# Sample items of differential attention: scaled probabilities and plain transposes in place of a diagonal matmul, member outputs on 128 PSUM rows, and a moved start of the out-projection

## The diff under test

For layer 1's samples VectorE multiplies the whole 128x576 probabilities by reciprocal and member factor, TensorE transposes them as they are (128x128 blocks, the 64 new keys into bank 5), and the values are computed for all 128 rows, so that each member has its own 64 rows in PSUM. ScalarE copies the lower 64 rows to `head_low`, and VectorE adds them to the upper ones. Rows 64 to 127 of the new keys' values and probabilities are zeroed beforehand. The first transposes of `o` stand one item later (`FIRST_T`), and the out-projection's first part stands behind that item's values instead of ahead of its probabilities. Several semaphores for gains become one.

```diff
-FIRST_T = 20
+FIRST_T = 21
...
 # GpSimd
                 pool.memset(o[DEC:P, 2, :], 0.0).then_inc(L["o_zeroed"], 1)
+                pool.memset(v_new[DEC:P, 2, :], 0.0).then_inc(L["o_zeroed"], 1)
...
 # ScalarE
-                    bank, q = ps[:, dT_bank(l, j), :], (DEC if l == 0 else P)
+                    bank = ps[:, dT_bank(l, j), :]
...
-                        A_(dT[:, j % 2, 0:4 * q], bank[:, 0:4 * q], ACT.Copy)
-                        A_(dT[0:DEC, j % 2, 4 * q:5 * q], new_keys_T(j, l), ACT.Copy).then_inc(L["dT_copied"], 1)
+                        A_(dT[:, j % 2, 0:4 * P], bank[:, 0:4 * P], ACT.Copy)
+                        A_(dT[0:DEC, j % 2, 4 * P:5 * P], new_keys_T(j, l), ACT.Copy).then_inc(L["dT_copied"], 1)
+                def move_head_low(j):
+                    act.wait_ge(L["pv_done"], B["pv_done"] + j + 1)
+                    if j >= 3:
+                        act.wait_ge(L["o_done"], B["o_done"] + j - 2)
+                    A_(head_low[:, :], ps[DEC:P, 6, 0:P], ACT.Copy).then_inc(L["head_low_moved"], 1)
...
                         if j >= 7:
                             norm_head(*its[j - 7])
+                        if t == 0 and p >= 1:
+                            move_head_low(j - 1)
                         if j == FIRST_T + 1:
                             o_high(0)
                     split_hi(OUT[l][3])
                     copy_dT(*its[-1])
                     square_head(*its[-3])
+                    move_head_low(3 * PAIRS - 1)
...
 # TensorE
-                    elif l == 0:
-                        for kb in range(PTILES):
-                            mm(bank[:, kb * DEC:(kb + 1) * DEC], pr[:, kb * P:(kb + 1) * P], diag[:, :], start=True, stop=True)
-                        ins = mm(new_keys_T(j, l), pr[:, PAST:PAST + DEC], diag[:, :], start=True, stop=True)
                     else:
                         pe.wait_ge(L["past_ev"], B["past_ev"] + min(p + 2, PAIRS))
+                        if l == 0 and p == PAIRS - 1:
+                            pe.wait_ge(L["o_lo"], 1)
                         for kb in range(PTILES):
                             tr(bank[:, kb * P:(kb + 1) * P], pr[:, kb * P:(kb + 1) * P], ident)
                         ins = tr(new_keys_T(j, l), pr[:, PAST:PAST + DEC], ident)
...
+                    if l == 0 and t == 2:
+                        out = ps[:, 6, 0:P]
+                        for kb in range(PTILES):
+                            mm(out, d[:, kb * P:(kb + 1) * P], v_past[:, p % 2, kb, :], start=(kb == 0), stop=False)
+                        mm(out, d[:, PTILES * P:(PTILES + 1) * P], v_new[:, 2, col:col + P], start=False, stop=True).then_inc(L["pv_done"], 1)
+                        return
...
-                        if j in (22, 23):
-                            if j == 22:
-                                pe.wait_ge(L["max_done"], B["max_done"] + 23)
-                            out_part(0, 0, 0, (0, 1) if j == 22 else (2, 3))
+                        if j == 23:
+                            out_part(0, 0, 0, (2, 3))
                         if j >= 1:
                             probs_T(j, p, t)
                             if first:
                                 past_keys(1)
                             values(*its[j - 1])
+                        if j == 22:
+                            pe.wait_ge(L["max_done"], B["max_done"] + 23)
+                            out_part(0, 0, 0, (0, 1))
                         if j == FIRST_T:
                             transposes(B, o, "o_normed", "o_tr", counts=(10,), only=(0,), banks=O_BANKS[0])
...
 # VectorE
-                        link(dve, "dve", v.tensor_tensor(r, r, lamw[:, 6:7], ALU.mult))
-                        v.tensor_scalar(diag[:, :], ident2[:, :], r, None, ALU.mult).then_inc(L["mixed"], 1)
+                        own = probs[:, j % 3, 0:KEYS[2]]
+                        v.tensor_scalar(own, own, r, lamw[:, 6:7], ALU.mult, ALU.mult).then_inc(L["mixed"], 1)
...
+                        v.memset(dT_0[DEC:P, :, 4 * P:5 * P], 0.0)
...
-                        v.tensor_copy(o[0:n, t, cs], ps[0:n, 6, 0:P]).then_inc(L["o_done"], 1)
+                        dve.wait_ge(L["head_low_moved"], p + 1)
+                        v.tensor_tensor(o[0:n, t, cs], ps[0:n, 6, 0:P], head_low[:, :], ALU.add).then_inc(L["o_done"], 1)
```

More of the change, by code:

```diff
@@ L229, in build @@
         lamw = sb("lamw", [P, 8])
-        ident2 = sb("ident2", [P, HD])
-        diag = sb("diag", [P, DEC])
         o_sq = sb("o_sq", [P, 2, P])
+        head_low = sb("head_low", [DEC, P])
         dist = sb("dist", [P, BIAS])
@@ L358, in build @@
         qk_gains_loaded, lam_loaded = S("qk_gains_loaded"), S("lam_loaded")
-        gain_loaded = [[S(f"gain_loaded{l}{i}") if l + i else None for i in range(2)] for l in range(2)]
+        gains_loaded = S("gains_loaded")
+        FFN_GAIN = [16, 48]
         gain_row_then_stores = S("gain_row_then_stores")
@@ L385, in build @@
             q_zeroed=1, bias_ready=0, alibi=16, past_tr=8, past_ev=8, scores_done=24, max_done=24, neg_done=24, exp_done=24,
-            mixed=24, dT_done=24, dT_copied=24, pv_done=24, o_done=24, o_zeroed=1, o_sqd=24, o_r=24, o_normed=24, o_tr=6,
+            mixed=24, dT_done=24, dT_copied=24, pv_done=24, o_done=24, o_zeroed=2, o_sqd=24, head_low_moved=8, o_r=24, o_normed=24, o_tr=6,
             o_hi=6, o_lo=6, out_done=2, low_out_moved=1, x_mid=3,
@@ L420, in new_keys_T @@
         def new_keys_T(j, l):
-            if l == 0:
-                return ps[0:DEC, DT_BANKS[0][j % 2], 4 * DEC:5 * DEC]
             return ps[0:DEC, 5, 0:P]
@@ L679, in _ @@
                     pool.dma_start(dist[:, :], A["c_dist"]).then_inc(L["alibi"], 16)
-                    pool.dma_start(gain[:, 1, :], A["norm_ffn"][0, :].partition_broadcast(P)).then_inc(gain_loaded[0][1], 16)
+                    pool.dma_start(gain[:, 1, :], A["norm_ffn"][0, :].partition_broadcast(P)).then_inc(gains_loaded, 16)
                 pool.wait_ge(L["tr0"], B["tr0"] + 2 * TILES)
@@ L684, in _ @@
                 pool.memset(o[DEC:P, 2, :], 0.0).then_inc(L["o_zeroed"], 1)
-                pool.wait_ge(L["o_zeroed"], B["o_zeroed"] + 1)
+                pool.memset(v_new[DEC:P, 2, :], 0.0).then_inc(L["o_zeroed"], 1)
+                pool.wait_ge(L["o_zeroed"], B["o_zeroed"] + 2)
                 for b in range(4):
@@ L756, in _ @@
                     pool.wait_ge(L["max_done"], B["max_done"] + 3 * PAIRS)
-                    pool.dma_start(gain[:, 1, :], A["norm_ffn"][1, :].partition_broadcast(P)).then_inc(gain_loaded[1][1], 16)
+                    pool.dma_start(gain[:, 1, :], A["norm_ffn"][1, :].partition_broadcast(P)).then_inc(gains_loaded, 16)
                 def store_h2(t):
@@ L776, in _ @@
                     pool.wait_ge(units_used, max(U.end for c in MOE[0] for U in c if U.slot == GAIN_SLOT))
-                    pool.dma_start(gain[:, 0, :], A["norm_mix"][1, :].partition_broadcast(P)).then_inc(gain_loaded[1][0], 16)
+                    pool.dma_start(gain[:, 0, :], A["norm_mix"][1, :].partition_broadcast(P)).then_inc(gains_loaded, 16)
                 pool.wait_ge(L["k_stored"], B["k_stored"] + 16 * 2 * TILES)
@@ L1329, in past_keys @@
                         pe.wait_ge(L["past_ev"], B["past_ev"] + p)
-                        if l == 1 and p >= 2:
+                        if p >= 2:
                             pe.wait_ge(L["dT_copied"], B["dT_copied"] + 3 * (p - 2) + 3)
@@ L1398, in values @@
                         pe.wait_ge(L["v_copied"], B["v_copied"] + 6)
+                        if l == 0:
+                            pe.wait_ge(L["o_zeroed"], 2)
                     if t == 2:
@@ L1411, in values @@
                         else:
-                            q = DEC if l == 0 else P
+                            q = P
                             for kb in range(PTILES):
@@ L1773, in _ @@
                 if l == 1:
-                    dve.wait_ge(gain_loaded[l][0], 16)
+                    dve.wait_ge(gains_loaded, 32)
                 def h_low(t, halves=(0, 1)):
@@ L1954, in _ @@
                         link(dve, "dve", v.tensor_copy(lamw[HD:P, 6:7], lamw[HD:P, 5:6]))
-                        link(dve, "dve", v.tensor_tensor(ident2[:, :], ident[:, 0:HD], ident[:, HD:P], ALU.add))
                 def take_o(j, p, t):
@@ L1996, in _ @@
                     row_max(*its[1])
-                dve.wait_ge(L["o_zeroed"], B["o_zeroed"] + 1)
+                dve.wait_ge(L["o_zeroed"], B["o_zeroed"] + 2)
                 for j, p, t in its:
@@ L2048, in _ @@
                     if t == 0:
-                        dve.wait_ge(gain_loaded[l][1], 16)
+                        dve.wait_ge(gains_loaded, FFN_GAIN[l])
                         if l == 0:
```

## What the kernel has to compute

```python
def diff_attention(h, k_past, v_past, ...):
    keys = jnp.concatenate([k_past, k_rows], axis=1)      # sample: 512 past + 64 new keys
    vals = jnp.concatenate([v_past, v_rows], axis=1)
    lam = exp(sum(lq1 * lk1)) - exp(sum(lq2 * lk2)) + lambda_init
    def probs(c):                                          # c: member 0 or 1 of a head
        logits = jnp.einsum('bqhd,bkhd->bhqk', q[..., c, :], keys[..., c, :])
        return masked_softmax(logits * scale + bias, mask)
    diff_map = probs(0) - lam * probs(1)
    o = jnp.einsum('bhqk,bkhe->bqhe', diff_map, vals)
    o = rms_norm(o, subln_gain) * (1.0 - lambda_init)
    return o @ w_out
```

## Baseline

| What | us |
|---|---|
| time, median of 3 runs | 930.84 (928.8 to 935.22) |
| span of the profiled execution, its own time | 935.2 |
| TensorE matmul busy | 910.9 (97%) |
| VectorE busy | 405.4 (43%) |
| ScalarE busy | 310.3 (33%) |
| GpSimd busy | 157.2 (17%) |
| from 136 to 148 us: TensorE, VectorE, ScalarE busy | 11.71, 8.98, 10.44 of 12.00 |
| from 172 to 184 us: the same | 11.29, 4.04, 4.30 of 12.00 |

### One profiled run, no edit

One profiled execution on the slowest core, in us unless ns is written; L12 is line 12 of the kernel. 1 busy time (PEld: TensorE's weight loads), 2 busy tenths in 40 slices (PEclk: granted clock), 3 DMA queues, 4 the chain that ended last, 5 costly groups with the idle time before them and its releaser, 6 DMA issues.

```text
span 935.2 us, 11814 instructions
## 1 busy us (share of the span) xinstructions
PE 910.9 (97%) x4562; PEld 554.3 (59%) x4562; DVE 405.4 (43%) x836; ACT 310.3 (33%) x648; POOL 157.2 (17%) x220
## 2 busy tenths in 40 slices
PE   8999999999999999999999999999999999999996
PEld 5877766786444434443777777777885344443433
DVE  6756577434222313234667645364434233223123
ACT  6444578532110111112445445454342111111110
POOL 3443332310000000000313354441010000000000
PEclk9999999998999999999999999999989999999999
DMA  9835641577999999999434464444887999999994
GB/s 320 268 126 193 175 155 51 207 283 278 409 423 422 423 421 421 413 421 408 132 108 136 125 188 145 127 139 168 362 328 280 411 419 423 422 422 422 422 423 176
DMA packets 56653, 271.04 MB, mean 290 GB/s; under 512 B 5841, under 2 KB 6081, under 8 KB 32018
## 3 DMA queue, kind: packets, MB, share of 16 engines
q1 hardware_dynamic: 47698, 242.14, 65.6%
q0 software_dynamic: 8896, 28.09, 9.2%
HBM read 260.44 MB, written 9.77 MB: 289 GB/s over the span
## 4 chain that ended last, share of the span: by engine, by line
PE 88%; DMA 5%; DVE 3%; ACT 1%; issue 1%; POOL 1%; SPq 0%; DVEq 0%; ACTq 0%; POOLq 0%
PE ps L1630 22%; PE ps L1648 11%; PE ps L1156 8%; PE ps L1157 7%; PE ps L1158 7%; DMA w_extra<-in_moe_w_up 3%; PE ps L1214 2%; PE ps L1215 2%; PE ps L1662 2%; PE ps L1663 2%; PE ps L1525 2%; PE ps L1183 2%; PE ps L1164 2%; PE ps L1410 2%; PE ps L1414 1%; PE ps L1608 1%
## 5 line engine op out<-in xcount | busy, mean ns | idle before, releaser
L1630 PE MATMUL ps<-w_extra,xT 128*64 128x512 f32 x512 | 162.5, 594 | 0.0
L1630 PE MATMUL ps<-w_raw,xT 128*64 128x512 f32 x320 | 141.7, 593 | 1.3 <-DMA w_extra<-in_moe_w_up 1.3
L1156 PE MATMUL ps<-w_hi,hT_hi 128*128 128x512 f32 x224 | 94.0, 420 | 0.5 <-DVE gate L1985 0.3
L1755 DVE TENSOR_TENSOR w_lo<-w_raw,w_hi 128x2048 fp32r<-128x2048 f32 x31 | 70.6, 2287 | 49.0 <-ACT w_hi L797 49.0
L1158 PE MATMUL ps<-w_hi,hT_lo 128*128 128x512 f32 x224 | 88.4, 395 | 0.0
L1157 PE MATMUL ps<-w_lo,hT_hi 128*128 128x512 f32 x224 | 88.4, 395 | 0.0
L1630 PEld LDWEIGHTS ps<-w_raw,xT 128*64 128x64 f32 x320 | 43.2, 137 | 72.6 <-issue 72.6
L1630 PE MATMUL ps<-w_more,xT 128*64 128x512 f32 x192 | 85.1, 594 | 0.0
L1648 PE MATMUL ps<-w_extra,hidT 128*64 128x512 f32 x240 | 82.8, 596 | 0.5 <-ACT hidT L1122 0.5
L1630 PEld LDWEIGHTS ps<-w_extra,xT 128*64 128x64 f32 x512 | 50.2, 137 | 49.6 <-issue 49.4
L1648 PE MATMUL ps<-w_raw,hidT 128*64 128x512 f32 x168 | 75.7, 597 | 0.0
(11 more groups left out here) (313 smaller groups left out, 1640.0 us busy)
## 6 DMA issues: line engine op xcount, KB each, us to landing
w_extra<-in_moe_w_up SPq DMA_DIRECT2D x35, 1024.0 KB, 16.7
w_extra<-in_moe_w_down SPq DMA_DIRECT2D x30, 1024.0 KB, 17.6
w_extra<-in_moe_w_gate SPq DMA_DIRECT2D x29, 1024.0 KB, 15.8
w_raw<-in_moe_w_gate SPq DMA_DIRECT2D x25, 1024.0 KB, 16.6
w_raw<-in_moe_w_down SPq DMA_DIRECT2D x21, 1024.0 KB, 16.2
w_raw<-in_fox_w_in SPq DMA_DIRECT2D x16, 1024.0 KB, 5.6
w_raw<-in_moe_w_up SPq DMA_DIRECT2D x15, 1024.0 KB, 12.0
w_more<-in_moe_w_up SPq DMA_DIRECT2D x14, 1024.0 KB, 20.8
```

The lines of the kernel that those rows point to most:

```text
L1156: mm(out, a_hi, b_hi, start=start, stop=False)
L1630: ins = mm(ps[j * CAP:(j + 1) * CAP, bank, :], xT[:, kb, j * CAP:(j + 1) * CAP], buffer(U.slot)[:, k * F:(k + 1) * F], start=(kb == 0), st ...
L1755: v.tensor_tensor(w_lo[:, U.slot, :], w_raw[:, U.slot, :], w_hi[:, U.hslot, :].bitcast(F32), ALU.subtract).then_inc(lo_ready, 1)
```

## A guess before measuring

TensorE was taken as nearly full, with in-order ScalarE setting each changed pair at roughly 7.2 us. Plus 1 us from the pairs, plus 2 from the end, less about 1 for gaps filled gave 932.5 us, range 926.5 to 938.

## Measured

New time over old: 1.0058, so slower.

The changed kernel takes 937.52 us (median of 16 runs, 932.9 to 944.13); the kernel before takes 933.05 us beside it (16 runs, 927.89 to 936.14). The ratio is 1.0058 with a 95% interval of 1.0034 to 1.0083: slower, by 4.5 us between the medians. The execution that was profiled took 943.29 us, one of the longest, with a span of 941.5 us.

The account below looks back on a forecast made before the run.

Parts of the forecast that it names:

- TensorE's gain in the eight pairs becomes waiting: Layer 1's attention: ScalarE, working in order, sets each pair at roughly 7.2 us, so TensorE's saved 5 us become waiting.
- 0.6 us per pair: Layer 1's pairs: TensorE work saved by plain transposes replacing the matmul with a diagonal, 5 us in eight pairs.
- VectorE's share of the chain before the change: Pairs before the change: half a microsecond of the chain of waits runs through VectorE, ahead of the sample's first transpose.
- The scaling: Layer 1's samples: VectorE scales 576 columns instead of 64, set beside its 0.76 us pass over 576 columns.
- The copy was put at 0.25 us: Layer 1's samples: ScalarE's move of the lower member, estimated at 0.25 us from a 64x64 copy's 0.20 us.
- about 2 us more before the last values: End of attention: first output transposes come one item later, adding about 2 us before the last values end.
- plus 1 us from the pairs: Layer 1's eight pairs: they add 1 us in all to the kernel's time.
- plus 2 from the end: End of attention: the later output transposes add 2 us to the kernel's time.
- less about 1 for gaps filled: After attention's delays: about 1 us is taken off the added time because gaps get filled.
- the side: Whole kernel: 932.5 us, slightly slower; the other side, ScalarE hiding its additions, was 927 us; within 1% had chance 0.86.
- the end of the last values, which releases the expert weights, shifts all that follows by as much: After attention: the last values' end releases the expert weights, at 173.34 before, and everything that follows shifts with it.

## Review

### Why the prediction had the pairs right and the size wrong

**What set the measured time.** The change made TensorE's work smaller and gave it new waits for ScalarE. The main cause is the place of one new copy in ScalarE's order: the move of a sample's lower member waits for that sample's values, and the next sample's exponentials, and the copies that TensorE needs, stand behind it. With this copy alone moved behind the exponentials, the changed kernel took 930.63 us, a ratio of 0.9976 (0.9951 to 1.0001) to the kernel before, against 1.0058 (1.0034 to 1.0083) with the copy where the change put it. The Trainium skill, PSUM — Partial Sum Buffer, section Engine vs sequencer instructions, says that ScalarE's queue is strictly first in, first out; the trace agrees, with 0.89 us of idle ScalarE per pair ahead of the copy.

**The size at equal clock.** Executions of one kernel differ by their mean granted clock, so the times were also set to one clock, 0.990, by a straight line through the executions (an estimate with one slope, 0.64 us for each 0.001 of clock; each time to within 0.5 to 0.8 us). The kernel before then takes 933.7 us and the changed one 937.4. With the copy behind the exponentials it takes 933.3, with the first output transposes back at their earlier place 935.3, with both 932.4, and with the very last copy put later 937.2. So the copy's place is worth 4.2 us, the transposes' place 2.1, the last copy nothing clear.

**The pairs.** Forecast: TensorE's gain in the eight pairs becomes waiting, since ScalarE sets the pair at roughly 7.2 us, and the pairs cost 1 us in all. That held: a pair took 7.27 us, where it had taken 7.18 and later 7.02, while TensorE's busy time in it fell from 7.03 to 6.08 us. Six pairs became 0.60 us longer. The copy moved behind the exponentials brought the pair to 6.65 us. The gain itself was mis-sized: 0.6 us per pair was forecast from the transposes, and TensorE lost 0.95 us of work. The forecast also put VectorE's share of the chain before the change at half a microsecond; it was some 1.5 us (144.42 to 145.96), which the result does not hang on.

**VectorE and ScalarE prices.** The scaling was put at the 0.76 us of another pass over 576 columns and took 0.62 us on average, off the path in the later pairs. The copy was put at 0.25 us and took 0.27.

**The stretch of the last items.** Forecast: about 2 us more before the last values, from output transposes that come one item later. From the seventh sample's first transposes to the last sample's values the time grew by 2.75 us, from 11.82 to 14.57. TensorE's wait ahead of the out-projection went from 0.30 to 1.55 us, with 0.77 more ahead of it, and in the profiled execution nine or so passes behind it ran at half clock, 0.43 instead of 0.23 us each. In an execution whose code is the same up to there and whose clock did not fall, the stretch was 13.02 us, so about 1.2 us of the growth are waits and 1.55 the clock. With that end alone put on the kernel before, the stretch grew by 1.46 us and the ratio was 1.0023 (1.0003 to 1.0042); with the transposes brought forward in the changed kernel it was 1.0029 (1.0005 to 1.0053). So the later transposes cost part of it, and somewhat more in company with the copy: the wait of 0.77 us is not there without it.

**What failed.** The step "plus 1 us from the pairs, plus 2 from the end, less about 1 for gaps filled" comes to 2, and the figure given, 932.5, lay 1.7 us over the 930.84 of the three executions known then; the medians of sixteen executions each, 933.05 and 937.52, differ by 4.5. Against that 933.05 the 932.5 would even be a small gain, so the side was right only against the lower median of three. The term that failed is "less about 1 for gaps filled". No gap was filled, and a new one opened: after the last values, the very last copy stands ahead of the normalizations that the next output transposes need, and TensorE's pause there grew from 0.71 to 2.12 us, 1.4 us that the forecast did not have. The forecast had no term for the clock either. In the profiled execution it fell to half twice between 168 and 184 us, each time after a pause; the mean clock of 0.79 in these 16 us puts the loss at some 3.4 us (an estimate). With the very last copy put behind the normalizations the pause was 1.26 us, but a wait of 0.71 us came behind it and no time was clearly won at equal clock.

**The other step that failed** is that the end of the last values, which releases the expert weights, shifts all that follows by as much. In the changed kernel the lag to the kernel before, counted from the first past keys' transposes, was 3.73 us at the last values, 5.15 at the next output transposes and 6.77 at the third tile's. With the copy behind the exponentials and the transposes earlier, the last values ended 3.40 us ahead of the kernel before, and the ratio was still 0.9998 (0.9973 to 1.0022): of the lead 0.39 us was left at the third tile's transposes.

**What stays open.** The changed kernel and the one with the copy moved lie 6.2 us apart in time, each taken against the kernel before that ran beside it (4.47 slower and 1.73 faster). At equal clock it is 4.2 us, and the profiled executions, both at a low mean clock, are 5.28 us apart at the third tile. The other 2 us go with the mean clock of the executions, 0.9894 and 0.9925 on average. Whether the change lowered the clock through its pauses, or chance did, was not shown. Nor was it shown what sets the pair at 6.65 us once the copy is moved.

### What to carry to other kernels

A copy added to an in-order engine is priced by what stands behind it, not by its length: 0.27 us of ScalarE, placed ahead of ready exponentials, cost 0.62 us per 7.27 us pair, and the whole of what TensorE had gained became waiting. Before an operation is taken from a busy engine, name the next engine's free time in that very stretch: here ScalarE was busy 5.89 us of a pair of 7.18 before, and 6.30 of 6.65 once its waits for the values were gone. Compare near-equal kernels at equal mean clock: the very last copy put later looked like half of the loss by its ratio, 1.0026 against 1.0058, and like nothing at equal clock. Follow a lag through several marks up to a later stage, for a lead at one of them can be gone at the next.

### What the runs showed of the hardware that was not expected

The granted clock fell to its lower level, 0.50, after pauses of TensorE of 1.4 to 2.1 us, but not after all of them: after 1.55 us in the changed kernel and 1.40 with the copy moved behind the exponentials, not after 1.51 with the later transposes alone put on the kernel before, nor after 1.54 with the very last copy put later. Of five pauses of 2.11 or 2.12 us after the last values, four were followed by a fall; the one in the changed kernel with the transposes brought forward was not. Only the levels 1.00 and 0.50 held for whole windows, and passes of 512 columns took 0.23 and 0.43 us. The Trainium skill, TensorE: Matmul & The Clock Gate, section Part 1: The HAM clock gate, names the same two levels, 2.4 and 1.2 GHz, which agrees with those passes.

The clock was also low in a stretch where TensorE did not pause. By window, the kernel before:

```profile
205.00:208.00 3.00, 3.00 (x26) 2.95 (x25) 1.28 (x1) 3.00 (x5) 0.75 (x2) 0.93 1.00 421
208.00:211.00 3.00, 3.00 (x15) 3.00 (x15) 0.24 (x2) 0.74 (x3) 0.60 (x1) 0.50 1.04 434
...
220.00:223.00 3.00, 3.00 (x16) 2.45 (x16) 2.41 (x7) 0.00 (x0) 0.00 (x0) 1.00 0.99 371
```

TensorE is busy 3.00 of 3.00 us in each window, with transposes, the router's matmuls of 20 columns and matmuls of 256 columns whose result nobody uses, and the clock is half from about 207.5 to 218 us. This stretch differs from execution to execution: from 200 to 230 us the mean clock was 0.83 here, 0.77 in the changed kernel and 0.94 with the transposes earlier. Time goes with the mean clock over the span: the changed kernel's executions with a mean clock of 0.996 took 933.4 to 934.9 us, those with 0.981 took 944.1.
